# Transposing normalised rows by DMA instead of on TensorE in a hybrid encoder block

**Profile.** One profiled execution on the slowest core, in us unless ns is written; L12 is line 12 of the kernel. 1 busy time (PEld: TensorE's weight loads), 2 busy tenths in 40 slices (PEclk: granted clock), 3 DMA queues, 4 the chain that ended last, 5 costly groups with the idle time before them and its releaser, 6 DMA issues.

```text
span 4176.3 us, 69445 instructions; the slowest of 8 cores (4152.7 to 4176.3 us)
## 1 busy us (share of the span) xinstructions
PE 4029.7 (96%) x23554; PEld 2158.3 (52%) x23554; DVE 2300.6 (55%) x3512; ACT 1554.7 (37%) x2693; POOL 408.3 (10%) x451
## 2 busy tenths in 40 slices
PE   5999999999899999999999999999999999999998
PEld 2444444444444444444444565555555666555554
DVE  1322267777465555655554665555555666555555
ACT  3444355665334343443343332222222333222222
POOL 1101033333210010100000000000000000000000
PEclk9999999999999999999999999999999999999999
DMA  8677687785647457465555655555555555555552
GB/s 179 184 179 177 140 242 249 248 247 203 198 121 158 115 141 162 124 152 128 138 163 139 218 196 208 180 199 206 197 198 203 201 189 190 192 206 190 200 187 96
DMA packets 283409, 756.29 MB, mean 181 GB/s; under 512 B 97458, under 2 KB 179378, under 8 KB 233726
## 3 DMA queue, kind: packets, MB, share of 16 engines
q1 hardware_dynamic: 248302, 546.99, 41.3%
q0 software_dynamic: 32464, 188.08, 17.7%
q10 hardware_dynamic: 2304, 16.78, 1.0%
HBM read 620.36 MB, written 196.20 MB: 196 GB/s over the span
## 4 chain that ended last, share of the span: by engine, by line
PE 84%; DMA 6%; SPq 2%; DVE 2%; ACT 2%; issue 2%; POOL 1%; DVEq 0%; ACTq 0%; POOLq 0%
PE pb L1253 64%; PE pb L1425 15%; PE pb L1382 3%; DMA cvo<-cvs 2%; ACT xt L770 2%; SPq L559 2%; PE pb L1246 1%; DMA xa<-x 1%; PE pb L1295 1%; SPq L408 1%; DMA cvs<-stage 1%; DMA yaps<-yapo 1%; DVE cvo L991 0%; PE pb L1304 0%; PE pb L1335 0%
## 5 line engine op out<-in xcount | busy, mean ns | idle before, releaser
L1253 PE MATMUL pb<-n2w,ring 128*128 128x257 bf16 (+1 forms) x8448 | 1237.8, 308 | 4.6 <-DVE act L1159 4.6
L1253 PEld LDWEIGHTS pb<-n2w,ring 128*128 128x128 bf16 x8448 | 819.3, 97 | 419.0 <-issue 5.3
L1425 PE MATMUL pb<-ring,act 128*128 128x512 bf16 x2816 | 610.4, 379 | 0.0
L901 ACT ACTIVATE gs<-pb 128x257 f32<-128x257 f32 x352 | 136.4, 387 | 1059.9 <-PE pb L1253 1051.1
L1253 PE MATMUL pb<-nT,wc 128*128 128x512 bf16 x2048 | 467.0, 381 | 7.8 <-DVE mat L1106 7.8
L1253 PE MATMUL pb<-wag,nT 128*128 128x512 bf16 x2048 | 456.1, 381 | 2.3 <-DVE nT L941 2.3
L1425 PEld LDWEIGHTS pb<-ring,act 128*128 128x128 bf16 x2816 | 275.4, 98 | 332.4
L1192 DVE TENSOR_TENSOR xd<-pb,xd 128x512 f32<-128x512 f32 x128 | 88.5, 691 | 488.1 <-PE pb L1425 488.1
L1253 PEld LDWEIGHTS pb<-nT,wc 128*128 128x128 bf16 x2048 | 198.8, 98 | 238.7 <-issue 14.3
L1253 PEld LDWEIGHTS pb<-wag,nT 128*128 128x128 bf16 x2048 | 199.0, 98 | 233.2 <-issue 8.1
L1168 DVE TENSOR_SCALAR c<-gs,cols_s 128x512 f32<-128x512 f32 x352 | 191.7, 545 | 192.9 <-ACT gs L904 189.8
(11 more groups left out here) (95 smaller groups left out, 3793.1 us busy)
## 6 DMA issues: line engine op xcount, KB each, us to landing
ring<-wupb SPq DMA_DIRECT2D x176, 1024.0 KB, 5.4
ring<-wdnb SPq DMA_DIRECT2D x64, 1024.0 KB, 6.7
cvs<-stage POOLq DMA_DIRECT2D x8, 4116.0 KB, 20.9
xa<-x SPq DMA_DIRECT2D x16, 2048.0 KB, 18.6
nT<-nTs SPq DMA_DIRECT2D x32, 1024.0 KB, 8.5
toep<-tapb SPq DMA_DIRECT2D x32, 1024.0 KB, 7.9
xc<-x SPq DMA_DIRECT2D x16, 2048.0 KB, 13.2
hs<-xc POOLq DMA_DIRECT2D x16, 2048.0 KB, 13.9
```

Source lines behind the costliest of these rows:

```text
L901: e.activation(out=gs[n % 3][:, 0:HN], in_=pbs[b][:, 0:HN], func=AF.Copy).then_inc(gA_ok, 1)
L1253: op = e.matmul(pbs[b][:, 0:n], lhsT=lhs(kb), rhs=rhs(kb), start=(kb == 0), stop=(kb == 7))
L1425: op = e.matmul(pbs[b][:], lhsT=act[:, fb * T + j * 128:fb * T + (j + 1) * 128], rhs=ws[:, kk, :], start=(fb == 0), stop=(fb == NFB - 1))
```

**Timings so far.**

| what | value |
|---|---|
| time, median of 3 | 4171.6 us |
| the profiled execution: its own time; span of the slowest core | 4177.33 us; 4176.3 us |
| PE busy | 4029.7 us, 96% of the span |
| DVE, ACT, POOL busy | 2300.6, 1554.7, 408.3 us |
| DMA moved | 756.29 MB, mean 181 GB/s |
| x tile load (xa<-x, 2048 KB), median from issue to landing | 18.6 us |
| nT tile load (nT<-nTs, 1024 KB), median from issue to landing | 8.5 us |
| chain that ended last | PE 84%, DMA 6%, the others 10% |

**Reference program.**

```python
n = rms_norm(x, norm1_g)
z_u, z_v, z_a, z_g, z_ga, z_gb = jnp.split(n @ w_in, 6, axis=-1)      # 1024 columns each
y_a = spatial_gating(gelu(z_u), gelu(z_v), sg_ln_g, sg_ln_b, sg_w, sg_b) @ w_a_out
y_b = conformer_conv(z_a, z_g, cv_dw_w, cv_dw_b, cv_ln_g, cv_ln_b) @ w_b_out   # GLU, conv of 31 taps, LayerNorm, silu
h = x + (sigmoid(z_ga) * y_a + sigmoid(z_gb) * y_b) @ w_o
n = rms_norm(h, norm2_g)
gate, val = jnp.split(n @ w_up, 2, axis=-1)                            # 2816 columns each
out = rms_norm(h + (gelu(depthwise_conv3(gate)) * val) @ w_down, final_g)
```

**Patch.** The rows are scaled by 1/rms and norm1_g on DVE alone (row1, with the gain replicated over the partitions), and four DMA transposes per tile, issued from ACT, write nT from SBUF to SBUF (turn1). For h the scaling stays on both engines, four DMA transposes are issued together in the third step of the next tile (turn2), and ACT multiplies n2T by norm2_g in place (gain2) two steps later. TensorE's transposes, their evacuations and the identity go; stage A rotates over 8 PSUM banks, not 6. The reorderings: the second half of the GLU weights is loaded after the first reciprocal root on GpSimd; the copies for the convolution (turn) stand ahead of the GELU evacuation of the same step; the first cvo load, and the LayerNorm on it, come about one tile earlier; the transposes of the branch (cb_T) stand behind groups 0, 2, 4, 6 of the output projection, not 0, 1, 3, 4.

```diff
+LN0_A = {16 * 14 + 10: 0, 16 * 14 + 14: 1, 16 * 15 + 2: 2, 16 * 15 + 6: 3}
+LN0_B = {16 * 14 + 12: 0, 16 * 15: 1, 16 * 15 + 4: 2, 16 * 15 + 10: 3}
-WO_CBT = {0: 0, 1: 1, 3: 2, 4: 3}
+WO_CBT = {0: 0, 2: 1, 4: 2, 6: 3}
...
 sp_program
             for k in range(2, NK):
                 q, i = TILES[k]
-                e.wait_ge(ns_d, 2 * (k - 1))
-                e.wait_ge(ns_a, 2 * (k - 1))
+                e.wait_ge(ns_d, 4 * (k - 1))
                 e.dma_start(out=xa[k % 2][:], in_=rows_of(x_d, q, i)).then_inc(x_ld[k % 2], 16)
...
+                if k == 13:
+                    e.wait_ge(cv_st, 16 * 8)
+                    load_cvo(e, 0)
+                    e.dma_start(out=b_rep[:], in_=rep_row(2)).then_inc(brp_ld, 16)
+                    e.dma_start(out=g_rep[:], in_=rep_row(1)).then_inc(brp_ld, 16)
                 b, u = P[("u", k, 7)]
                 e.wait_ge(full[b], u)
...
 pool_program
-            for i, blk in ((0, G), (1, A), (2, G + 1), (3, A + 1)):
-                if i == 2:
-                    e.wait_ge(wag_ld[1], 16)
+            for i, blk in ((0, G), (1, A)):
                 e.dma_start(out=flat(wag[i]), in_=wm.ap()[blk]).then_inc(wag_ld[i], 16)
...
             def store_nT(k):
-                e.wait_ge(nt_d, 4 * (k + 1))
-                e.wait_ge(nt_a, 4 * (k + 1))
+                e.wait_ge(t1_ld[k % 2], 64 * (k // 2 + 1))
...
             rms_pow(0, ms_ok, 1, rs_ok)
+            e.wait_ge(wag_ld[1], 16)
+            for i, blk in ((2, G + 1), (3, A + 1)):
+                e.dma_start(out=flat(wag[i]), in_=wm.ap()[blk]).then_inc(wag_ld[i], 16)
             store_nT(0)
...
 act_program
-            def scale1(k): ...
-            def evac1(k, kbs): ...
+            def turn1(k, j):
+                e.wait_ge(ns_d, 4 * k + j + 1)
+                if j == 0 and k >= 2:
+                    e.wait_ge(nt_st[k % 2], 16 * (k // 2))
+                    b, u = P[("a", k - 2, 7)]
+                    e.wait_ge(full[b], u)
+                e.dma_start_transpose(out=nT[k % 2][:, :, j * 128:(j + 1) * 128],
+                                      in_=n_t[:, j * D:(j + 1) * D]).then_inc(t1_ld[k % 2], 16)
...
+                        if k == 0 and s >= 5:
+                            turn1(1, s - 5)
+                        if k >= 1 and 1 <= s <= 4:
+                            turn1(k + 1, s - 1)
+                    if k == 0 and s == 7:
+                        turn1(1, 3)
...
                 for s in range(8):
+                    turn(16 * k + s + 1)
                     j, half = divmod(s, 2)
...
-                    turn(16 * k + s + 1)
                 for hd in range(8):
+                    turn(16 * k + 8 + hd + 1)
...
+            def turn2(k):
+                e.wait_ge(ns2_d, 2 * (k + 1))
+                e.wait_ge(ns2_a, 2 * (k + 1))
+                if k >= 1:
+                    e.wait_ge(n2_st, 16 * k)
+                for j in range(4):
+                    e.dma_start_transpose(out=n2T[:, :, j * 128:(j + 1) * 128],
+                                          in_=n2r[:, j * D:(j + 1) * D]).then_inc(t2_ld, 16)
+
+            def gain2(k, kb):
+                if kb == 0:
+                    e.wait_ge(t2_ld, 64 * (k + 1))
+                e.activation(out=n2T[:, kb, :], in_=n2T[:, kb, :], func=AF.Copy, scale=n2_g(kb)).then_inc(n2_a, 1)
...
-                        if 3 <= ob <= 6:
-                            evac2(k - 1, 2 * ob - 6)
-                            evac2(k - 1, 2 * ob - 5)
+                        if ob == 2:
+                            turn2(k - 1)
+                        if ob >= 4:
+                            gain2(k - 1, 2 * ob - 8)
+                            gain2(k - 1, 2 * ob - 7)
...
 dve_program
+            def row1(k, j):
+                if j == 0:
+                    e.wait_ge(rs_ok, k + 1)
+                    if k >= 1:
+                        e.wait_ge(t1_ld[(k - 1) % 2], 64 * ((k - 1) // 2 + 1))
+                e.scalar_tensor_tensor(out=n_t[:, j * D:(j + 1) * D], in0=xa[k % 2][:, j, :], scalar=rstd[:, j:j + 1],
+                                       in1=n1rep[:], op0=ALU.mult, op1=ALU.mult).then_inc(ns_d, 1)
...
+                    if k + 1 < NK and 0 <= s - (0 if k else 4) < 4:
+                        row1(k + 1, s - (0 if k else 4))
...
 pe_program
-            def rows_T(tag, k, kbs, src): ...
             for k in range(NK):
                 nt = nT[k % 2]
-                e.wait_ge(nt_d, 4 * (k + 1))
-                e.wait_ge(nt_a, 4 * (k + 1))
+                e.wait_ge(t1_ld[k % 2], 64 * (k // 2 + 1))
...
-                    if k + 1 < NK and t1_after(k, s):
-                        if 0 in t1_after(k, s):
-                            e.wait_ge(ns_d, 2 * (k + 2))
-                            e.wait_ge(ns_a, 2 * (k + 2))
-                        rows_T("t1", k + 1, t1_after(k, s), n_t)
```

More of the change, by code:

```diff
@@ L78, in put @@
         self.at[key] = (b, self.fills[b])
[L81 to L87, removed]
-WO_CBT = {0: 0, 1: 1, 3: 2, 4: 3}
+WO_CBT = {0: 0, 2: 1, 4: 2, 6: 3}
 def plan_banks():
     P = Banks()
-    for kb in range(8):
-        P.put(("t1", 0, kb), 6 + kb % 2)
     for k in range(NK):
         for s in range(8):
[L99 to L103, removed]
+            P.rotate(("g", k, s), 8)
+            P.rotate(("a", k, s), 8)
         if k == 1:
             for g4 in range(2):
-                P.rotate(("rows", g4), 6)
+                P.rotate(("rows", g4), 8)
     for k in range(NK):
@@ L130, in plan_banks @@
                 P.rotate(("yb", k, ob - 1), 6)
-            if k >= 1 and 3 <= ob <= 6:
-                for kb in (2 * ob - 6, 2 * ob - 5):
-                    P.put(("t2", k - 1, kb), 6 + kb % 2)
         P.rotate(("yb", k, 7), 6)
@@ L144, in plan_banks @@
             P.rotate(("val", k, fb), 8)
-            if k == 0 and 3 <= fb <= 6:
-                for kb in (2 * fb - 6, 2 * fb - 5):
-                    P.rotate(("t2", NK - 1, kb), 8)
         for idx in range(8):
@@ L192, in build_nc @@
     cols_d = dt_in("cols", [128, 32 + 4 * NFB])
-    reps_d = dt_in("reps", [5, D])
+    reps_d = dt_in("reps", [6, D])
     sgwT = dt_in("sgwT", [128, D])
@@ L217, in sem @@
             return es.enter_context(nc.semaphore(name))
-        ident = at("ident", [128, 128], 0, BF16); flip = at("flip", [128, 128], 256, BF16)
+        flip = at("flip", [128, 128], 256, BF16)
         ones = at("ones", [128, 128], 512, BF16)
@@ L234, in build_nc @@
         nT = [at("nT%d" % i, [128, 8, T], 16384 + 8192 * i, BF16) for i in range(2)]
+        n1rep = at("n1rep", [128, D], 12288)
         n_t = at("n_t", [128, 4096], 32768, BF16)
@@ L278, in build_nc @@
         ge = [at("ge%d" % i, [128, T], 94304 + 2048 * i) for i in range(2)]
-        n1_g = lambda kb: cols[:, kb:kb + 1]
         n2_g = lambda kb: cols[:, 8 + kb:9 + kb]
@@ L286, in build_nc @@
         pbs = [es.enter_context(nc.psum_tensor("pb%d" % i, [128, T], F32)) for i in range(8)]
-        ptrs = [pb.bitcast(BF16) for pb in pbs]
         full = [sem("full%d" % b) for b in range(8)]
@@ L323, in build_nc @@
         rs_ok = sem("rs_ok")
-        ns_d = sem("ns_d"); ns_a = sem("ns_a")
-        nt_d = sem("nt_d"); nt_a = sem("nt_a")
+        ns_d = sem("ns_d")
+        t1_ld = [sem("t1_ld%d" % i) for i in range(2)]
+        n1_ld = sem("n1_ld")
+        t2_ld = sem("t2_ld")
         sig_ok = sem("sig_ok")
@@ L384, in sp_program @@
             e.dma_start(out=xa[0][:], in_=rows_of(x_d, 0, 0)).then_inc(x_ld[0], 16)
+            e.dma_start(out=n1rep[:], in_=rep_row(5)).then_inc(n1_ld, 16)
             e.dma_start(out=cols[:], in_=cols_d.ap()).then_inc(vec_ld, 16)
@@ L413, in sp_program @@
             e.wait_ge(z_st, 128)
-            e.wait_ge(ns_d, 2 * NK)
-            e.wait_ge(ns_a, 2 * NK)
+            e.wait_ge(ns_d, 4 * NK)
             e.wait_ge(hg_st[0], 16 * (NT // 2))
@@ L462, in sp_program @@
                 if k == 13:
[L463 to L469, removed]
+                    for i in range(2, 9):
                         load_wc(i)
@@ L564, in pool_program @@
             e.memset(mhalf[:], -0.5).then_inc(cst_ok, 1)
-            e.memset(ident[:], 0.0).then_inc(cst_ok, 1)
             e.memset(flip[:], 0.0).then_inc(cst_ok, 1)
@@ L568, in pool_program @@
             e.memset(zer[:], 0.0).then_inc(cst_ok, 1)
-            e.wait_ge(cst_ok, 5)
-            e.affine_select(out=ident[:], in_=ident[:], pattern=[[-1, 128]], compare_op=ALU.not_equal, fill=1.0,
-                            base=0, channel_multiplier=1).then_inc(cst_ok, 1)
+            e.wait_ge(cst_ok, 4)
             e.affine_select(out=flip[:], in_=flip[:], pattern=[[1, 128]], compare_op=ALU.not_equal, fill=1.0,
@@ L646, in pool_program @@
                         e.tensor_tensor(out=vrs[:, j:j + 1], in0=vr[:, j:j + 1], in1=mhalf[:, 0:1], op=ALU.pow).then_inc(vrs_ok, 1)
-                    if k == NK - 1 and s in (3, 5, 7, 9):
-                        ln_pow(0, s // 2 - 1)
+                    if 16 * k + s in LN0_A:
```

(81 more changed lines are left out.)

**After the run.** The kernel now needs 3.6% more time.

The kernel with the change takes 4321.6 us (the mean of two executions, 4313.6 and 4329.6) against 4170 to 4174 us: 1.036 times the time of before, 95% interval 1.031 to 1.041. It is slower. The profiled execution took 4313.56 us, with a span of 4312.5 us on its slowest core, core 4.

A forecast was written before the change was run, and what follows sets the result against it. TensorE, busy 452 of the projection stage's 462 us, was taken to set the pace. Savings of 27, 27, 5, 15 and 12 us sum to 86: 4171.6 - 86 = 4086 us, 8 times in 10 between 4025 and 4215.

The forecast's parts named there:

- TensorE's transposes cost about 1.8 us a tile in two stages: Projection and merging stages: without 32 row transposes per tile, about 1.78 us each tile, TensorE saves 27 us in each stage.
- Moving a weight load off the first reciprocal root: Start, first tile: the root on GpSimd stood behind a weight load; moving that load gives perhaps 5 us.
- The convolution's copies ahead of the GELU: Convolution: issuing its copies before the GELU takes about half of TensorE's 29.9 us wait for them, 15 us.
- the spread of the branch transposes: Output projection: spacing the branch's transposes over it removes most of the 14.7 us waited for cboT, 12 us.
- The four issues in a row hold ACT: Merging stage: four transpose issues in a row hold ACT and may give back part of the gain; no size given.
- the cvo load sometimes ends last: Merging stage: ACT's issues and h's later store fall where a load sometimes ends last; gain partly lost, no size given.
- the store of the normalised h: Merging stage: this store comes later and meets the loads of the convolution's output; no size given.
- The strongest case against: Four transposes taking 37 us outlast the projection tile by 8 us, hold ACT over 20 us a tile; about 4400 us.

**Why the prediction was wrong.**

The prediction was 4086 us, faster by 2%; the kernel took about 4322. **The main cause: the four DMA transposes of h were issued from ACT in the third step of each merging tile, while the load of the convolution's output (cvo) and other large transfers were under way.** There an issue did not return at once. Four took 9.5 to 34 us of ACT's queue, and the gate's evacuation (gat) waited behind them, so that TensorE waited 61.9 us for it; cvo landed later, so that DVE waited 228 us for it in place of 102, and TensorE 75.5 us for DVE's product mat. With the issue moved to SP, behind that load, the kernel took 4127 to 4139 us; with the same row on ACT three steps later it took 5.3 us in most tiles and the kernel 4171 to 4190; with the transposes of h back on TensorE and all else as in the change it took 4175 us.

Point by point:

- *TensorE's transposes cost about 1.8 us a tile in two stages, 54 us in all.* The removal was real: TensorE executes 1,024 matmuls fewer. In the merging stage (C) it shows once ACT is free: with the four transposes issued from SP the stage took 1181 us, 29 less than before. In the projection stage (A) TensorE's busy time fell by 25 us (473.5 to 448.4), as forecast, but the stage by only 8.3, because TensorE now stood idle for 24.6 us in it, 7.5 before. The DMA engines were busy for 0.85 of the stage, 0.74 before. The tile is paced by another chain: DVE scales a row set, ACT issues, the transpose lands in about 9 us, and only then may the next tile's matmuls start. A late tile of the chain in order of time after the change:

```profile
425.32 8.81 PE pb L1212 x40
434.53 7.19 ACTq L699
444.54 9.55 DMA nT<-n_t
```

  One such issue takes 7.2 us where the median is 1.3, and the tile 29.0 us (425.32 to 454.33) against 29.4 before and 27.6 of matmuls.
- *Moving a weight load off the first reciprocal root gives 5 us at the start.* It lost 24: the first four transposes now stood among the loads of weights and of the next x tiles. Timeline of the start after the change:

```profile
20.96 40.61 ACTq L699 DMA_TRANSPOSE nT<-n_t  x4
...
32.30 1.14 POOL L576 DMA_DIRECT2D wag<-wm  x2 [12.81 <-DMA wag<-wm]
...
63.89 2.72 PE L1212 MATMUL pb<-wag,nT 128*128 128x512 bf16 x6 [63.89 <-DMA nT<-n_t]
```

  The root was indeed ready earlier (the rows were scaled from 20.8 us on), but the transposes took until 61.6 us to issue. Which of the loads beside them (weights at 12.4 and 32.3 us, 2 MB of x each at 23.1 and 25.2 us) held them is open.
- *The convolution's copies ahead of the GELU give 15 us, the spread of the branch transposes 12.* Both waits went (29.9 to 0.5 us, 14.7 to 0.2). Of the first, 9.7 us arrived in the length of stage B, where other waits grew: for the scaled v rows from 6.9 to 14.4 us, for the evacuation of the convolution from 1.3 to 15.9, for the load of nT from 1.5 to 8.5.
- *The four issues in a row hold ACT, the cvo load sometimes ends last: part of the gain may be given back.* This is the step that failed: the hold and the late load were named, but as a remark that got no term in the sum. The term is about 150 us: the merging stage grew by 113 us although some 40 us of savings were forecast in it. It adds up from the two waits for gat and mat, 137 us less 8 us before, and about 24 us of clock: the same 5,540 matmuls were busy for 1154.8 us against 1131.1 with the issue on SP. One part of the remark was wrong in kind: the store of the normalised h did not move, it was issued 10.7 us ahead of the next cvo load, and 11.4 us before the change. The windows over the stage, of the kernel with the change and of the one that issues from SP (us, busy us by engine, granted clock, DMA share, GB/s):

```profile
1106.00:2412.00 1306.00, 1154.83 (x5541) 526.94 (x5539) 639.39 (x969) 461.29 (x687) 110.90 (x123) 0.94 0.72 141
```

```profile
1095.00:2259.00 1164.00, 1131.10 (x5540) 522.65 (x5539) 639.43 (x969) 463.18 (x685) 110.69 (x123) 0.99 0.68 158
```

  A stalled TensorE paid twice here: the granted clock, of the levels 2.4 and 1.2 GHz, averages 0.94 in place of 0.99 over the stage, and behind the 4.13 us wait for gat at 1305.14 us two groups of eight matmuls took 2.41 and 3.10 us in place of 1.89.
- *The strongest case against: the four transposes of a tile take 37 us to land, hold ACT at the first in-place gain for over 20 us a tile, and the kernel takes about 4400 us.* The gains waited 16.9 us in all. The time went into issuing the transposes, not into waiting for their landing. That 4400 us lies nearer to the 4322 measured than the forecast does is luck: the mechanism was another.
- *How much of it is the hold alone?* With the issue on SP and 16 us of plain copies on ACT at the same place, the kernel took 4183 to 4197 us, 55 to 60 more than without them; with 7.9 us of copies 4125 to 4130, none more. So TensorE bears about 12.6 us of a held ACT, and what a row takes beyond that it loses: with the change these excesses add up to the 61.9 us that it waited for gat. The rest of the loss is the late load and the clock. How it divides between those to a few us is not settled: no run kept the meeting with the loads and freed ACT. Nor is it settled which transfer makes the issues long: besides the cvo load, the load of xc, the store of h and a copy of weights stand there, and the longest row of the stage, 34 us, came after the last cvo load.

The Trainium skill, in "DMA: Bandwidth & Descriptors", section "Issuing engines are not separate DMA queues", says that DMAs of all issuing engines share the same 16 DMA engines and interleave, and that the time to initiate one is usually small beside the DMA. The trace agrees with the first (DVE's wait for the cvo load of SP rose from 102 to 228 us when ACT's transposes stood beside it); for the transposes of h the second did not hold: one took 3.1 us to issue in the median and up to 20.3 us, and landed 10.5 us after its issue in the median.

**What to carry to other kernels.**

A DMA moved onto a compute engine's queue costs that engine the time of the issue, which no busy share shows: look for the engine's queue in the chain and for "issue" as what ended its idle time, and price it from a stretch with the DMA load of the place where it will stand. Put such issues where few transfers are under way, or on an engine that computes nothing and behind the load that ends last, and know how long the computing engine may be held (here about 12.6 us). When work is taken off the bound engine, ask first whether the transfers that replace it meet a load that already ends last in some tiles.

**What the runs showed of the hardware.**

- A DMA transpose of 128 x 1024 bf16 from SBUF to SBUF took 1.3 us to issue and 3.3 us to land in the sixth step of a tile (medians of the run with the late row; the shortest issue was 1.23 us), 3.1 and 10.5 us when issued in the third step (medians of the change), and up to 31 us to issue at the start, among the loads of weights and x. The 128 of them are the growth of ACT's queue from 2,304 to 137,472 packets: 1,056 packets of about 248 bytes each.
- By the shares of that queue (1.0% before, 8.2% after, of 16 engines over the span) the 33.6 MB took about 310 us of all engines, some 108 GB/s while their packets ran (an estimate from these shares). The Trainium skill, in "Advanced Engine Details and Errata", section "X-Bar Transpose (TRN2)", puts transposes level with plain DMAs, with 350 to 400 GB/s to be expected. By the same shares the plain DMAs of SP's queue (547.5 MB in 41.2%) run at about 308 GB/s, so under this load the transposes were about three times slower, and the measurement decides. With the rows of h issued three steps later the share was 6.3%, by the same estimate about 150 GB/s.
- ACT may be held for about 12.6 us in the merging stage before TensorE, running on its banks and buffers, has to wait. Three kernels give the same figure: 16.0 us of copies less 3.4 us of wait, the 34.05 us row of the change less 21.5, the 30.9 us row of the late issue less 18.3.
